# The causal mask of three attention stages: added by VectorE in PSUM, or by a bf16 product on TensorE

## What was changed

The two bf16 products per step and their two tables are gone. VectorE adds the mask, in f32, to the last 128 key columns of both maps in PSUM with one operation, and waits for it, before it takes the maxima.

```diff
                 for m in range(maps):
-                    nc.tensor.matmul(sc[b][:, m, 0:nk], st.q[m], st.k[m][:, 0:nk], start=True, stop=False)
-                for m in range(maps):
-                    mm = nc.tensor.matmul(sc[b][:, m, nk - P:nk], k.ident_half[:], k.causal_half[:], start=False, stop=True)
+                    mm = nc.tensor.matmul(sc[b][:, m, 0:nk], st.q[m], st.k[m][:, 0:nk], start=True, stop=True)
                 mm.then_inc(scores_ready, 1)
...
                 dve.wait_ge(scores_ready, n + 1)
                 if n >= 2:
                     dve.wait_ge(exp_ready, maps * (n - 1))
+                diagonal = sc[b][:, :, nk - P:nk]
+                chain(nc.vector.tensor_tensor(diagonal, diagonal, k.causal_bias[:].unsqueeze(1).to_broadcast([P, maps, P]), ALU.add))
                 nc.vector.tensor_reduce(neg[:, b, :], sc[b][:, :, 0:nk], X, ALU.max, negate=True).then_inc(bias_ready, 1)
...
     def vector(self, dve, n):
-        k = self.k
-        if n == 34:
-            dve.wait_ge(self.loaded, 16 * self.count)
-            k.nc.vector.tensor_copy(k.ident_half[:], k.ident[:])
-            k.nc.vector.tensor_copy(k.causal_half[:], k.causal_bias[:])
+        pass
...
         k.ident, k.causal_bias = k.sb("ident", [P, P]), k.constant("causal_bias")
-        k.ident_half, k.causal_half = k.sb("ident_half", [P, P], BF16), k.sb("causal_half", [P, P], BF16)
```

## The computation

```python
def block(c):
    s0 = c * ATTN_BLOCK
    qb = lax.dynamic_slice_in_dim(q, s0, ATTN_BLOCK, axis=1)
    s = jnp.einsum('bqhd,bkhd->bhqk', qb, k, preferred_element_type=jnp.float32) * scale
    mask = kpos[None, :] <= (s0 + jnp.arange(ATTN_BLOCK))[:, None]
    p = _masked_softmax(s, mask)
    return jnp.einsum('bhqk,bkhd->bqhd', p.astype(v.dtype), v)
```

## The kernel as it stood

| what | before |
|---|---|
| median of 3 runs | 2780.19 us (2777.75 to 2789.94) |
| span of the profiled execution (no other time is kept for it) | 2781.7 us |
| TensorE matmul busy | 2600.8 us (93%) |
| TensorE weight load busy | 1761.6 us (63%) |
| VectorE busy | 1350.6 us (49%) |
| ScalarE busy | 748.9 us (27%) |
| mask products: start of the first and last, in `mix` | 249.6 and 312.4 us |
| mask products: start of the first and last, in `att0` and `att1` together | 1576.1 and 2357.4 us |

### One profiled run, no edit

The page is one execution under the profiler, slowest core; times in us unless marked ns, Lnnn a source line. Parts: engine busy times, 40 slices in busy tenths (PEclk is TensorE's granted clock), DMA queues, the critical chain, the costliest instruction groups (busy, mean ns, idle before and its releaser), DMA issues. The chain is left out here.

```text
span 2781.7 us, 56770 instructions
## 1 busy us (share of the span) xinstructions
PE 2600.8 (93%) x21835; PEld 1761.6 (63%) x21836; DVE 1350.6 (49%) x2762; ACT 748.9 (27%) x1652; POOL 300.7 (11%) x449
## 2 busy tenths in 40 slices
PE   6998889899998888999979999999999999999998
PEld 6976683344432323443448667888888766888887
DVE  2236744444443434444565775543344676543333
ACT  4235530000000000000023565422234266433222
POOL 4111002222221212222210000000000000000000
PEclk8999999999999989999989999999999999999999
DMA  7254159999999999899983200232223310122221
GB/s 228 82 193 141 72 238 382 419 419 403 419 420 408 413 419 408 339 419 418 418 314 128 107 2 18 88 112 102 91 91 102 107 37 2 69 91 98 91 99 53
DMA packets 170890, 588.47 MB, mean 212 GB/s; under 512 B 28238, under 2 KB 55694, under 8 KB 121512
## 3 DMA queue, kind: packets, MB, share of 16 engines
q1 hardware_dynamic: 158112, 562.91, 51.7%
q0 software_dynamic: 10192, 18.09, 1.9%
q10 hardware_dynamic: 2360, 4.29, 0.4%
HBM read 573.54 MB, written 17.45 MB: 212 GB/s over the span
## 5 line engine op out<-in xcount | busy, mean ns | idle before, releaser
L2774 PE MATMUL moe_up<-expert_w,mod 128*32 128x512 f32 x3200 | 393.2, 618 | 50.8 <-DMA expert_w<-in_exp_w_up 25.9
L2839 ACT ACTIVATE mod<-mod 128x256 f32<-128x256 f32 x85 | 35.5, 417 | 965.8 <-DVE mod L2875 965.8
L2774 PEld LDWEIGHTS moe_up<-expert_w,mod 128*32 128x32 f32 x3200 | 115.9, 112 | 277.7 <-issue 210.9
L2774 PE MATMUL moe_up<-ring,mod 128*32 128x512 f32 x1784 | 223.3, 620 | 25.4 <-DMA ring<-in_exp_w_up 19.2
L423 ACT ACTIVATE feed_w<-ring 128x1024 fp32r<-128x1024 f32 (+1 forms) x160 | 153.8, 1035 | 263.4 <-PE feed_bank L370 263.4
L2783 PE MATMUL moe_down<-expert_w,mod 128*32 128x256 f32 x3568 | 218.0, 387 | 1.7 <-DVE mod L2886 1.7
L368 PE MATMUL feed_bank<-feed_w,mlp_u_hi 128*128 128x512 f32 x512 | 199.3, 389 | 0.0
L370 PE MATMUL feed_bank<-feed_w,mlp_u_lo 128*128 128x512 f32 x512 | 199.2, 389 | 0.0
L369 PE MATMUL feed_bank<-feed_w,mlp_u_hi 128*128 128x512 f32 x512 | 199.2, 389 | 0.0
L2783 PEld LDWEIGHTS moe_down<-expert_w,mod 128*32 128x32 f32 x3568 | 133.2, 113 | 98.1 <-issue 43.7
L437 DVE TENSOR_TENSOR feed_w<-ring,feed_w 128x1024 fp32r<-128x1024 f32 (+1 forms) x160 | 185.3, 1220 | 13.2 <-ACT feed_w L423 12.9
(11 more groups left out here) (561 smaller groups left out, 5007.2 us busy)
## 6 DMA issues: line engine op xcount, KB each, us to landing
expert_w<-in_exp_w_up SPq DMA_DIRECT2D x153, 1024.0 KB, 10.5
expert_w<-in_exp_w_down SPq DMA_DIRECT2D x83, 1024.0 KB, 10.2
ring<-in_exp_w_up SPq DMA_DIRECT2D x80, 1024.0 KB, 10.4
ring<-in_w_ff SPq DMA_DIRECT2D x32, 2048.0 KB, 8.6
ring<-in_exp_w_down SPq DMA_DIRECT2D x32, 1024.0 KB, 10.0
ring<-in_ada_w SPq DMA_DIRECT2D x12, 2048.0 KB, 11.0
x<-in_exp_w_up SPq DMA_DIRECT2D x23, 1024.0 KB, 10.2
x<-in_exp_w_down SPq DMA_DIRECT2D x13, 1024.0 KB, 10.3
```

Source lines behind the costliest of these rows:

```text
L2774: mm = nc.tensor.matmul(up[quarter[q], :], rowsT[:, c, :], w[:, q], start=(c == 0), stop=(c == UPS - 1))
L2839: nc.scalar.activation(sig, gate, ACT.Sigmoid, scale=ALPHA).then_inc(sig_ready, 1)
```

## A guess before measuring

The prediction took a chain across engines, with no engine full alone, to set the attention steps. It added 30 x 0.34 + 90 x 0.15 = 24 us for 2803 us, 8 in 10 between 2786 and 2822.

## Timing with the edit

Change in run time: +0.56%.

The changed kernel takes 2799.06 us (median of 6 runs, 2796.01 to 2800.67) against 2782.88 us (6 runs, 2777.75 to 2789.94): 16.2 us or 0.56% slower, ratio 1.0056 with a 95% interval of [1.0041, 1.007].

The account below looks back on a forecast made before the run.

Parts of the forecast that it names:

- this chain: Attention stages: scores, maxima, exponentials, transposes, values, next scores across engines set the step; the addition comes in front of the maxima.
- The two removed products: TensorE, each of 120 attention steps: removing two bf16 products gives back 0.12 us per step, at most 14 us in all.
- The addition and the wait for its end: VectorE, in front of the maxima: a 128x256 addition in PSUM, estimated at 0.46 us from a 0.42 us copy.
- With 512 keys ScalarE already waits: ScalarE, 12 steps with 512 keys: waits 7.4 us for maxima, 0.6 us each, so all 0.34 us count there.
- the 0.34 us by which the chain gets longer: From scores to maxima, per step: 0.46 us for the addition minus 0.12 us for the removed products.
- The price: All 120 attention steps: 0.34 us for the longest quarter, 0.15 us for the others, 30 x 0.34 + 90 x 0.15 = 24 us.
- the forecast of 24 us: Whole kernel: the loss summed over 120 attention steps, giving a predicted time of 2803 us.
- slower: Whole kernel: the changed kernel is slower by more than half a per cent; chance 0.77.
- within half a per cent: Whole kernel: the changed kernel's time stays within half a per cent of the kernel before; chance 0.17.

## Looking back

### Why the prediction was right in direction and range, and not in its parts

The main cause of the 16.2 us (2782.88 to 2799.06 us): VectorE's addition of the mask stands between the scores and the maxima, on the chain that releases ScalarE's exponentials. With the addition alone put in front of the maxima, and TensorE's products kept, the kernel took 2801.52 us, 18.6 us more than the 2782.95 us of the kernel before measured beside it; with an addition of the same shape behind the maxima, into a buffer that nothing reads, it took 2784.93 us, 2.0 us more. That the addition lies on this chain is what the prediction said, and it was right. In one later stage the number of times that ScalarE waits for a maximum went from 11 to 26 when the mask moved, and stayed at 11 with the addition behind.

The steps of the prediction, in short, one by one:

- The two removed products give TensorE back 0.12 us per step, at most 14 us in all. Right as a bound, and two thirds of it counts in the later stages: leaving the mask out of the 96 later steps altogether made the kernel 8.6 us faster, 0.08 us per step by the lengths of the two stages (4.00 and 3.75 us for 48 steps each).
- The addition and the wait for its end take 0.46 us. Right: 0.431 us by the group, and 1628.12 to 1628.58 us from its start to that of the maxima in the timeline after. The Trainium skill (VectorE: DVE Perf Modes, section "The TRN2 errata — SBUF-src ops pay a fixed extra latency per instruction") gives a formula for an fp32 addition of two tensors, from which 0.424 us is an estimate for 256 columns; the row is 2% above it with the operand in PSUM, and 0.415 us was measured with all operands in SBUF.
- With 512 keys ScalarE already waits 0.6 us for each maximum (7.4 us in 12 steps), so all of the 0.34 us by which the chain gets longer counts there. This step failed. The 7.4 us were not twelve waits of 0.6 us: the table of waits has one of 6.9 us, for the first maximum of the stage, and 1.9 us in ten others. In the later stages no two successive turning backs moved apart by more than 0.28 us before the last three steps, whatever the number of keys.
- The price is 0.34 us for a quarter of the 120 steps and 0.15 us for the others, 24 us in all. The term was too large. From the start of `att0` to the 45th turning back the stage grew by 2.94 us, 0.065 us per step, not the 0.2 us that the sum has on average. Part of the later maximum is eaten by ScalarE's wait for the transposes, which fell from 36.4 to 32.9 us in the stage.
- What the prediction didn't have at all is the clock at the stage ends. There TensorE waits for a copy by ScalarE that stands behind the last exponentials; the addition lengthened that wait from 1.61 to 2.01 us, and then the granted clock was 0.53 where it had been full. From the 45th to the last turning back the later stages grew by 1.95 and 1.82 us. With unused products in that wait the clock stayed at 1.00, and 1.49 and 1.44 us of this came back, in the mixed stage 1.60 us: 4.5 us in all, over a quarter of the loss. The Trainium skill (TensorE: Matmul & The Clock Gate, section "What's actually happening") puts it as "the default state is throttled, and activity releases the throttle"; both traces agree with that (0.53 behind the wait, 1.00 with the wait filled).
- Nor did it set the mixed stage apart. There VectorE has other work beside the attention (4.79 of 5.00 us busy in one stretch after the change), and 24 steps lost 5.35 us, as much as 48 steps elsewhere. Of this 1.6 us is the clock at the end, as the filled wait showed. How the remaining 3.7 us split between the place of the addition, VectorE's time and a clock that is low in other places stays open: behind the maxima the addition still cost 2.5 us there, and the stage differs by 0.9 us between kernels that have the same code for it. Its clock differs between them too: with the mask left out of the later stages alone, the granted clock was 0.50 in 276 to 286 us, where it was 1.00 before. So a low clock in the middle of this stage can't be put down to the change.

The parts of a later stage add up: 7.4 us for the addition, 3.9 us back for the products, and 1.5 us for the clock make 5.0 us; 4.89 and 4.72 us were measured. That the forecast of 24 us came as near 16.2 us as it did is in part luck: the sum puts 19 us on the 96 later steps, where 9.6 us were measured, and 3.8 us of these lie in the last three steps of the two stages, which it had not set apart. A step that was priced too high and a loss that was missing offset each other. The interval of the loss, 0.41 to 0.70%, also holds the half per cent at which the prediction parts "slower" from "within half a per cent", so the runs don't decide between these two.

### What to carry to other kernels

Ask of an added operation first whether it stands between two engines of a chain, and only then whether its engine has time left: in a later stage an addition of 0.43 us cost 0.15 us per step in front of the maxima (7.4 us in 48), and one of the same shape, 0.42 us long, cost 0.006 us behind them (0.29 us in 48). Before a group's idle time is divided by its count, look at the table of waits for the longest one; the fill of a stage can be nearly all of it. And where a change lengthens a wait of TensorE by some tenths, read the granted clock behind that wait too.

### What the runs showed of the hardware that I had not expected

The same wait of TensorE was followed by either clock. With the addition in front and the products kept, the last long wait was 2.07 us in both later stages; in `att0` the eight transposes behind it took 1.04 us, in `att1` 1.77 us:

```profile
1705.29 0.33 PE L1147 MATMUL att_o<-ident,att_heads 128*128 128x128 f32 x1 [2.07 <-ACT att_heads L1194]
1705.45 1.04 PE L1128 MATMUL att_t<-ident,att_p 128*128 128x128 f32 x8
...
2376.71 0.33 PE L1147 MATMUL att_o<-ident,att_heads 128*128 128x128 f32 x1 [2.07 <-ACT att_heads L1194]
2376.88 1.77 PE L1128 MATMUL att_t<-ident,att_p 128*128 128x128 f32 x8
```

The stage's end cost 8.37 and 9.76 us accordingly, 1.39 us apart with the same instructions. In the mixed stage a wait of 1.71 us was followed by the lower clock in the changed kernel (0.58 in the next 4 us), and one of 1.76 us by the full clock (1.00) with the addition in front and the products kept. All nine stage ends with a wait of 1.61 us (before, with the addition behind, and with no mask in the later stages) kept the full clock, and four of the six with 1.71 to 2.07 us lost it. So in this range the length of the wait alone doesn't tell which clock follows, and a single trace prices such a wait only to within that 1.4 us.
